# Spreading a cumulative row across partitions by a matmul instead of a DRAM round trip

### Which function is being tuned?

```python
def forgetting_attention(q, k, v, fg_logit, b_f):
    log_f = jax.nn.log_sigmoid(fg_logit.astype(jnp.float32) + b_f.astype(jnp.float32))
    cum = jnp.cumsum(log_f, axis=1)              # (B, S, H)
    cum_k = jnp.transpose(cum, (0, 2, 1))
    ...
        logits = jnp.einsum('bqhd,bkhd->bhqk', qb, k).astype(jnp.float32) * scale
        logits = logits + cb[..., None] - cum_k[:, :, None, :]
        logits = jnp.where(causal, logits, -jnp.inf)
        p = jax.nn.softmax(logits, axis=-1).astype(v.dtype)
        return jnp.einsum('bhqk,bkhd->bqhd', p, v)
```

### What does the change do?

The row no longer goes through DRAM. VectorE multiplies `cumT` by one column of the identity, which zeroes all rows but the head's; TensorE multiplies a matrix of ones with that 8 x 512 tile, which puts the row on all partitions of the PSUM bank `O`, right after the transposes of V; VectorE reads the bias's first operand from there. The store, the eight loads and their waits are gone. ScalarE's walk over heads 1 to 7, unrolled before, becomes a loop on the engine. TensorE's wait for the head before to have left `O` moves from the P times V product to the new matmul.

```diff
-    cum_dram = nc.dram_tensor("cum_dram", [HEADS, S], fp32, kind="Internal").ap()
...
-        cum_rows = rope_q[:, 0, :]
+        cum_row = rope_q[0:SSD_HEADS, 0, :]
...
-            def turn_head_v(h):
+            def turn_and_spread(h):
 
                 pe.wait_ge(acc_taken, T_HEAD1 + 4 * h + 3)
                 turn_v(M, vT)
+                pe.wait_ge(cum_row_ready, h + 1)
+                if h:
+                    pe.wait_ge(feat_done, h)
+                mm(O[:, :], ones[0:HEADS, :], cum_row[0:HEADS, :]).then_inc(cum_spread, 1)
...
             def attn_pv1(a):
                 pe.wait_ge(v_ready, a + 1)
-                if a:
-                    pe.wait_ge(feat_done, a)
                 head_pv(a, 0)
...
-                project(tile_at(T_HEAD1, 4 * h + 3), first + 2, between=lambda: turn_head_v(h))
+                project(tile_at(T_HEAD1, 4 * h + 3), first + 2, between=lambda: turn_and_spread(h))
...
-            def load_cum_row(a):
-                act.dma_start(cum_rows, cum_dram[a:a + 1, :].to_broadcast([P, S])).then_inc(cum_loaded, 16)
...
-                if j == 1:
-                    act.wait_ge(cum_ready, 1)
-                    act.dma_start(cum_dram, cumT[0:HEADS, :]).then_inc(cum_stored, 16)
-                if j == 2:
-                    act.wait_ge(consts, 1)
-                    act.wait_ge(cum_stored, 16)
-                    load_cum_row(0)
+            act.wait_ge(cum_ready, 1)
             exp_gate(1)
-            for h in range(1, HEADS):
+            with step.loop(1, HEADS, 0) as h:
                 head_exps(h - 1)
-                load_cum_row(h)
...
+            def pick_cum_row(a):
+                signal(V.tensor_scalar(cum_row[0:HEADS, :], cumT[0:HEADS, :], ident[0:HEADS, at(a)], None, MULT),
+                       cum_row_ready, a + 1)
+
             def logit_bias(a):
 
-                dve.wait_ge(cum_loaded, 16 * (a + 1))
+                dve.wait_ge(cum_spread, a + 1)
                 for i in range(QB):
                     n = P * (i + 1)
-                    step(stt(bias[:, i, 0:n], cum_rows[:, 0:n], cumN[:, i, at(a)], causal[:, S - n:S], SUB, ADD))
+                    step(stt(bias[:, i, 0:n], O[:, 0:n], cumN[:, i, at(a)], causal[:, S - n:S], SUB, ADD))
...
+            pick_cum_row(0)
             take_v(0, 1)
             with step.loop(1, HEADS, 18) as h:
...
                 head_finish(a, a, a + 1)
+                pick_cum_row(h)
                 take_v(0, h + 1)
```

More of the change, by code:

```diff
@@ L224, in block_kernel @@
         cum_ready, cum_turned = sem("cum_ready"), sem("cum_turned")
-        cum_stored, cum_loaded = sem("cum_stored"), sem("cum_loaded")
+        cum_row_ready, cum_spread = sem("cum_row_ready"), sem("cum_spread")
         scores_done, logits_ready = sem("scores_done"), sem("logits_ready")
@@ L445, in _ @@
             project(tile_at(T_HEAD1, 2), 2, between=turn_cum)
-            project(tile_at(T_HEAD1, 3), 3, between=lambda: turn_head_v(0))
+            project(tile_at(T_HEAD1, 3), 3, between=lambda: turn_and_spread(0))
             for h in range(1, HEADS):
```

### Where does the old version spend its time?

How to read it: one execution, slowest core, us unless ns; L and a number is a source line. 1 busy time by engine, 2 the same in 40 slices (tenths; PEclk the granted TensorE clock), 3 DMA queues, 4 the chain that set the end, 5 groups by cost and what they waited for, 6 DMA issues and landing times.

```text
span 1817.9 us, 22002 instructions
## 1 busy us (share of the span) xinstructions
PE 1755.4 (97%) x7922; PEld 1414.4 (78%) x7922; DVE 1010.8 (56%) x1374; ACT 574.7 (32%) x796; POOL 717.2 (39%) x303
## 2 busy tenths in 40 slices
PE   7999999999999999999899999999989999999996
PEld 6888888888888877888778777777748777778885
DVE  4344433333222645114588989897599766576226
ACT  5322232222222224123633333243352323251111
POOL 3443334343444434442344424243314333325455
PEclk9999999999999999999999999999999999999998
DMA  5422222333333334331433223222213222217322
GB/s 200 128 88 87 89 97 83 97 87 91 97 96 92 95 91 139 116 125 61 174 93 105 80 61 93 70 83 80 70 35 103 71 69 73 78 57 255 127 82 93
DMA packets 51260, 177.68 MB, mean 98 GB/s; under 512 B 5352, under 2 KB 5608, under 8 KB 50032
## 3 DMA queue, kind: packets, MB, share of 16 engines
q1 hardware_dynamic: 41472, 152.13, 27.2%
q10 hardware_dynamic: 9712, 24.48, 3.8%
HBM read 168.18 MB, written 8.40 MB: 97 GB/s over the span
## 4 chain that ended last, share of the span: by engine, by line
PE 75%; DVE 20%; ACT 2%; issue 2%; POOL 1%; ACTq 0%; DMA 0%; DVEq 0%; SPq 0%; POOLq 0%
PE bank L331 74%; DVE gate L1074 3%; DVE feats L1062 2%; DVE bias L1062 2%; DVE bias L1556 1%; PE bank L335 1%; DVE top L1552 1%; DVE probs L1062 1%; DVE gT L1418 1%; DVE gate L1102 1%; DVE nmax L1097 1%; DVE probs L1109 1%; DVE wide L1411 1%; POOL w_lo L309 1%; DVE feats L1398 1%
## 5 line engine op out<-in xcount | busy, mean ns | idle before, releaser
L309 POOL TENSOR_TENSOR w_lo<-raw,w_hi 128x1024 fp32r<-128x1024 f32 x280 | 691.5, 2474 | 1084.4 <-ACT w_hi L717 1084.4
L331 PE MATMUL bank<-planes_hi,w_hi 128*128 128x512 f32 (+1 forms) x1792 | 710.3, 396 | 19.5 <-DVE w_lo L1133 9.9
L331 PE MATMUL bank<-planes_lo,w_hi 128*128 128x512 f32 (+1 forms) x1792 | 695.4, 388 | 0.0
L331 PE MATMUL bank<-planes_hi,w_lo 128*128 128x512 f32 (+1 forms) x1776 | 688.5, 388 | 0.0
L717 ACT ACTIVATE w_hi<-raw 128x1024 fp32r<-128x1024 f32 x280 | 296.9, 1060 | 903.4 <-PE bank L331 886.2
L331 PEld LDWEIGHTS bank<-planes_hi,w_hi 128*128 128x128 f32 x1792 | 339.7, 190 | 104.2 <-issue 31.0
L331 PEld LDWEIGHTS bank<-planes_lo,w_hi 128*128 128x128 f32 x1792 | 340.1, 190 | 70.2 <-issue 4.8
L331 PEld LDWEIGHTS bank<-planes_hi,w_lo 128*128 128x128 f32 x1776 | 336.2, 189 | 67.9
L331 PE MATMUL bank<-w_hi,planes_hi 128*128 128x512 f32 x512 | 201.2, 393 | 4.2 <-DVE planes_lo L1078 4.2
L331 PE MATMUL bank<-w_lo,planes_hi 128*128 128x512 f32 x512 | 200.1, 391 | 0.0
L331 PE MATMUL bank<-w_hi,planes_lo 128*128 128x512 f32 x512 | 200.1, 391 | 0.0
(11 more groups left out here) (249 smaller groups left out, 1371.7 us busy)
## 6 DMA issues: line engine op xcount, KB each, us to landing
raw<-in_stream SPq DMA_DIRECT2D x282, 512.0 KB, 3.6
h_rows<-feats ACTq DMA_DIRECT2D x4, 1024.0 KB, 7.0
feats<-in_x_t SPq DMA_DIRECT2D x3, 1024.0 KB, 11.1
rope_q<-cum_dram ACTq DMA_DIRECT2D x8, 256.0 KB, 3.3
bias<-in_x_rows ACTq DMA_DIRECT2D x2, 1024.0 KB, 6.0
probs<-in_x_rows ACTq DMA_DIRECT2D x2, 1024.0 KB, 7.4
bias<-h_rows ACTq DMA_DIRECT2D x2, 1024.0 KB, 7.5
probs<-h_rows ACTq DMA_DIRECT2D x2, 1024.0 KB, 8.4
```

The lines of the kernel that those rows point to most:

```text
L309: nc.gpsimd.tensor_sub(w_lo[:, s, :], raw[:, s, :], w_hi[:, s, :].bitcast(fp32)).then_inc(lo_ready, 1)
L331: return nc.tensor.matmul(o, a, b, start=start, stop=stop)
```

### What were the times without the change?

| | |
|---|---|
| time, median of 3 (lowest, highest) | 1818.86 us (1817.42, 1819.65) |
| the profiled execution: its own time, its span | 1819.65 us, 1817.9 us |
| TensorE busy (share of the span) | 1755.4 us (97%) |
| VectorE busy | 1010.8 us (56%) |
| ScalarE busy | 574.7 us (32%) |
| GpSimd busy | 717.2 us (39%) |
| chain that ended last, by engine | PE 75%, DVE 20%, ACT 2% |

### What was expected?

TensorE was taken as the limit through the first attention stage; removed DMAs gave about 0, the VectorE multiply was off the path, and eight matmuls added 7.0 us: 1818.9 + 7.0 = 1825.9 us, range 1823.0 to 1829.0.

### Faster or slower?

Run time went up by 0.52%.

The changed kernel took 1828.38 us (median of 4, 1827.57 to 1829.67) against 1818.89 us before (median of 4, with one execution more than in the table above): 9.5 us more, ratio 1.0052, interval 1.0037 to 1.0067. The profiled execution took 1829.15 us; its span is 1827.4 us, 9.5 us longer than the span before.

The account below looks back on a forecast made before the run.

Parts of the forecast that it names:

- That TensorE is the limit, so that an added instruction lengthens the span by its full cost: First attention stage: TensorE covers a head of about 49.5 us end to end, so instructions added there count in full.
- the fear that the VectorE-heavy stage behind would hide the delay: Later stage: part of the strongest counter-case, delay absorbed there, leaving +2 us, 1821; no separate chance given.
- That the removed store and loads give back nothing: Attention stage: one small store and eight 256 KB broadcast loads are off the path; gain about 0.
- That the multiply on VectorE is free: Each head, after its last product: the 8x512 multiply, even at 2 us, fits into 5.04 us of VectorE idle time.
- The bias was to wait about 0.3 us for the new matmul: VectorE's bias in each head: a wait of about 0.3 us for the new matmul, staying off the path.
- That one matmul costs 0.88 us, 7.0 us in all: TensorE, attention stage: one full-fp32 matmul of 512 columns per head costs 0.88 us; eight cost 7.0 us.
- the forecast's one rival: New matmul: its 0.88 us is hidden or half the size, 8 rows costing less; +2 us, 1821; no separate chance given.

### Why was the prediction right in direction and short in size?

**The main cause.** The kernel became 9.5 us slower (1818.89 to 1828.38 us) because the change puts one more full-fp32 matmul per head into TensorE's stream, which is the chain of waits through the whole attention stage. Each costs 1.24 us there, as the piece of the chain that holds it shows (29.44 us before, 30.68 after); eight make 9.92 us. Added alone to the kernel before, with the DRAM round trip kept, the matmul cost 8.8 us, with the same 30.68 us pieces, and the stage grew by 9.97 us, against 10.01 us with the whole change. Left out again in seven of eight heads, with all else changed, it let the pieces return to 29.44 us and the time to 1821.8 us.

**That TensorE is the limit, so that an added instruction lengthens the span by its full cost: right.** The three other pieces of the chain through a head (1.09, 18.54 and 0.44 us) kept their lengths to 0.01 us, and the 9.37 us by which the end of the stage moved in the profiled execution were 9.5 us at the end of the span. Nothing later absorbed it; the fear that the VectorE-heavy stage behind would hide the delay did not come true.

**That the removed store and loads give back nothing: right as far as the runs resolve it.** VectorE had not been waiting for them before, and the changed kernel is, at 1828.38 us, no faster than the one that keeps them and has the matmul besides, 1827.69 us.

**That the multiply on VectorE is free: right.** It took 0.68 us, of the 2 us allowed, inside idle time of about 5 us, and moving TensorE's wait for it ahead of the transposes of V changed nothing (1828.72 us, pieces of 30.68 us). The bias was to wait about 0.3 us for the new matmul. It began 0.61 us behind VectorE's copy of V, as it had before, and 0.59 us behind it both in a later head of the changed kernel and in the same head with the matmul left out: no wait for the matmul shows.

**That one matmul costs 0.88 us, 7.0 us in all: this term was too small.** It measured 1.24 us. The 0.88 us came from fp32 matmuls of 128 rows (1280 columns in 2.19 us). That is the price of the columns: with ones in 128 rows, and zeros in the 120 rows that this adds to the head's tile, the same matmul cost 0.84 us a head, and the kernel took 1825.02 us, which is close to the forecast of 1825.9. The other 0.40 us come with the 8 rows. TensorE's weight loader idles 0.17 us ahead of the narrow weights and 0.76 us behind them, and the next wide weights begin to load only as their own matmul starts; with 128 rows the first of these gaps was gone and the second was 0.24 us. That hit the forecast's one rival from the wrong side: it thought a matmul of 8 rows might cost less. The measured 1828.38 us lies near the upper end of the stated range of 1823.0 to 1829.0. No term of the sum leads there: that the range held it is owed to its width.

The Trainium skill, page "TensorEngine Tiling (Array Packing)", section "Key Properties", says that changing the tiling mode drains TensorE. The two idle times and their shrinking with 128 rows agree with that, if 8 rows between 128 are such a change; no row here shows the mode, so this reason for the 0.40 us is argued and not shown. On the columns, the Trainium skill, page "FP8 and Floating Point Precision", section "TensorE Precision Notes", gives four passes through the array for true fp32; here 0.84 us is 3.7 times the 0.227 us of a single projection record, which is near that.

**The price stood in the trace of before.** A later stage of that kernel multiplies ones of 16 rows with a 16x512 tile. Its timeline on TensorE, at one of the sixteen places where such a matmul stands (two records each):

```profile
1097.29 0.29 PEld L331 LDWEIGHTS bank<-gT,ones 16*128 16x128 f32 x2 [0.17 <-issue]
1097.29 1.12 PE L331 MATMUL bank<-gT,ones 16*128 16x512 f32 x2
1098.34 0.19 PEld L331 LDWEIGHTS bank<-planes_hi,w_hi 128*128 128x128 f32 x1 [0.76 <-issue]
1098.34 0.50 PE L331 MATMUL bank<-planes_hi,w_hi 128*128 128x512 f32 x1
```

From the narrow load to the next wide one pass 1.05 us (1097.29 to 1098.34), with 0.17 us of idle loader ahead and 0.76 us behind: the figures of the new matmul to the hundredth. The 0.76 us stand at all sixteen places; the idle time ahead is 0.17 us at eight of them and 0.33 to 0.35 us at the others. With the 0.17 us the price is 1.05 to 1.22 us, and 8.4 to 9.8 us for eight. The row that has the same shape of weights, not only the same type, was the one to price from.

**What stays open.** The kernel with one matmul left was 2.9 us above before where 1.24 us of its pieces explain it, and the kernel with the matmul alone fell 0.7 us short of the changed one. The rest of the change (the loop on ScalarE, the multiply, the bias out of PSUM) does not show in the stage in which it runs: 0.01 and 0.04 us by the two lengths of the stage. In the profiled execution of the first, the excess came behind the stage, where the granted clock was 0.91 over 20 us in which it was 1.00 before, and 0.89 against 0.92 over 65 us; why the clock was lower there, and whether the change has a part in that, was not settled. The intervals of both runs are wide enough (0.7 to 4.4 us above before for the first, 6.9 to 12.0 us for the second) that the rest of the change may cost nothing.

### What carries over to other kernels?

Here TensorE's stream was the chain, and replacing a hidden DMA by a matmul was paid in full, small as its data were. Price a new matmul from a row with its own number of weight rows and its own neighbours; between wide matmuls a contraction over 8 rows cost half as much again as one padded with zeros to 128 rows (1.24 against 0.84 us). Look first whether anyone waits for the DMA: here nobody did.

### What did the runs show of the hardware that was not expected?

- Fewer rows cost more: 8 rows 1.24 us, 128 rows 0.84 us, for the same 512 columns in fp32. Moving the semaphore waits left the 1.24 us as they were.
- The first bias instruction of a head, 128x128, took 1.98 us with its operand in SBUF and 0.35 us with it in PSUM, both while GpSimd made a low part (mean of the eight heads 2.05 and 0.35 us). With only the matmul added and the operand left in SBUF the mean stayed at 2.05 us. The lines of GpSimd and VectorE, before and then after:

```profile
159.84 2.39 POOL L309 TENSOR_TENSOR w_lo<-raw,w_hi 128x1024 fp32r<-128x1024 f32 x1 [5.25 <-ACT w_hi L717]
...
160.40 1.98 DVE L1062 SCALAR_TENSOR_TENSOR bias<-rope_q,cumN 128x128 f32<-128x128 f32 x1 [0.61 <-DVE vN L1128]
```

```profile
161.68 2.39 POOL L308 TENSOR_TENSOR w_lo<-raw,w_hi 128x1024 fp32r<-128x1024 f32 x1 [5.19 <-ACT w_hi L718]
...
162.35 0.35 DVE L1053 SCALAR_TENSOR_TENSOR bias<-bank,cumN,rope_q 128x128 f32<-128x128 f32 x1 [0.61 <-PE bank L330]
```

  Before, VectorE's instruction ended at 162.38, just behind GpSimd's at 162.23. After, it ran at 162.35 to 162.70 in the midst of GpSimd's. It frees about 1.7 us of VectorE a head, of which the new multiply takes 0.7 us; both are off the chain, so nothing is gained here. Why the operand's place matters was not tested.
